# Another order of query matmuls and expert sums on TensorE in a PEER layer

**Profiler page.** The page is one execution under the profiler, slowest core; times in us unless marked ns, Lnnn a source line. Parts: engine busy times, 40 slices in busy tenths (PEclk is TensorE's granted clock), DMA queues, the critical chain, the costliest instruction groups (busy, mean ns, idle before and its releaser), DMA issues.

```text
span 3353.0 us, 35264 instructions
## 1 busy us (share of the span) xinstructions
PE 2449.4 (73%) x12383; PEld 1739.5 (52%) x12383; DVE 2109.7 (63%) x4440; ACT 937.2 (28%) x1488; POOL 1047.8 (31%) x1060
## 2 busy tenths in 40 slices
PE   4997555545544998555445533899999999999998
PEld 3755222222111865322222200679888987997797
DVE  6965766657664975776767664665555556556654
ACT  2411111001101520110111000554455445545543
POOL 0102666666664100666666665010000001000100
PEclk9998677767665999766667765889999999999999
DMA  8764999999998872999999999525543542555253
GB/s 317 283 223 150 376 386 389 375 370 369 346 370 331 316 282 70 365 387 395 387 392 361 346 377 360 180 87 188 188 151 126 196 142 101 188 190 176 101 184 130
DMA packets 311815, 892.92 MB, mean 266 GB/s; under 512 B 22424, under 2 KB 31616, under 8 KB 311552
## 3 DMA queue, kind: packets, MB, share of 16 engines
q0 software_dynamic: 147456, 536.94, 41.4%
q1 hardware_dynamic: 164224, 354.32, 29.6%
HBM read 890.13 MB, written 1.05 MB: 266 GB/s over the span
## 4 chain that ended last, share of the span: by engine, by line
PE 48%; issue 16%; POOL 15%; DVE 10%; another core or an unknown queue 5%; DMA 4%; ACT 2%; SPq 0%; DVEq 0%; POOLq 0%; ACTq 0%; PEld 0%
PE lin L776 8%; PE lin L778 8%; PE lin L777 8%; POOL proj L2494 8%; POOL vbuf L2507 4%; POOL ring L2507 3%; PE lin L746 3%; PE psS L1022 3%; PE lin L1069 2%; DVE proj L2172 2%; DMA proj<-in_expert_u,eidx 2%; PE psT L778 2%; PE psT L777 2%; PE psS L777 2%
## 5 line engine op out<-in xcount | busy, mean ns | idle before, releaser
L2172 DVE CUSTOM_DVE_ANT_0 proj<-proj,psT 128x1024 f32<-128x1024 f32 x512 | 605.2, 1219 | 205.4 <-DMA proj<-in_expert_u,eidx 125.5
L1732 DVE TENSOR_TENSOR weights_split<-ring,weights_split 128x1024 fp32r<-128x1024 f32 (+1 forms) x360 | 431.7, 1207 | 376.1 <-ACT weights_split L1516 373.1
L2494 POOL DMA_INDIRECT proj<-in_expert_u,eidx x512 | 484.1, 945 | 547.3 <-DVEq L2146 317.0
L1516 ACT ACTIVATE weights_split<-ring 128x1024 fp32r<-128x1024 f32 (+1 forms) x376 | 391.5, 1046 | 467.7 <-PE lin L778 291.6
L1069 PE MATMUL lin<-ring,rowb 128*32 128x512 f32 x896 | 248.3, 816 | 208.8 <-issue 140.1
L2543 POOL TENSOR_TENSOR weights_split<-ring,weights_split 128x1024 fp32r<-128x1024 f32 x16 | 37.9, 2379 | 999.7 <-ACT weights_split L1516 999.7
L1069 PE MATMUL lin<-vbuf,rowb 128*32 128x512 f32 x1024 | 205.0, 846 | 193.5 <-issue 117.6
L776 PE MATMUL lin<-weights_split,xT_high 128*128 128x512 f32 (+1 forms) x736 | 296.3, 403 | 16.8 <-issue 8.2
L2507 POOL DMA_INDIRECT vbuf<-in_expert_v,pT x256 | 241.1, 942 | 195.5 <-remote 93.1
L1022 PE MATMUL psS<-xT,ring 128*128 128x256 f32 x1024 | 278.3, 439 | 28.8 <-issue 12.8
L778 PE MATMUL lin<-weights_split,xT_high 128*128 128x512 f32 (+1 forms) x736 | 289.5, 393 | 0.0
(11 more groups left out here) (286 smaller groups left out, 5088.3 us busy)
## 6 DMA issues: line engine op xcount, KB each, us to landing
ring<-in_mlp_w_up SPq DMA_DIRECT2D x32, 2048.0 KB
ring<-in_mlp_w_down SPq DMA_DIRECT2D x32, 2048.0 KB
ring<-in_w_in SPq DMA_DIRECT2D x16, 2048.0 KB
ring<-in_w_query SPq DMA_DIRECT2D x16, 2048.0 KB
vbuf<-in_ada_w SPq DMA_DIRECT2D x12, 2048.0 KB, 12.0
ring<-in_diff_w_in SPq DMA_DIRECT2D x12, 2048.0 KB
ring<-in_ada_w SPq DMA_DIRECT2D x8, 2048.0 KB, 15.0
ring<-in_moba_w_in SPq DMA_DIRECT2D x6, 2048.0 KB
```

What stands on the lines that cost most here:

```text
L1516: act.activation(part(p, 0, kind, w), raw_piece(slot, p, kind, w), ACT.Copy).then_inc(hi_ready, 1)
L1732: dve.tensor_tensor(part(p, 1, kind, w), raw_piece(slot, p, kind, w), part(p, 0, kind, w).bitcast(F32), ALU.subtract).then_inc(lo_ready, 1)
L2172: dve.tensor_tensor_reduce(ubuf[:, n % GB, :], ubuf[:, n % GB, :], x_row, 1.0, 0.0, ALU.mult, ALU.add, hdot[:, cb, k:k + 1]).then_inc(h_re ...
L2494: pool.indirect_dma_start(out=ubuf[:, (16 * cb + k) % GB, :], out_offset=None, in_=table["u"], in_offset=bass.IndirectOffsetOnAxis(ap=eidx ...
```

**Starting point.**

- median of three runs: 3351.41 us (3349.57 to 3354.77)
- the profiled execution: 3354.77 us, span 3353.0 us, granted clock 0.839
- PE busy: 2449.4 us, 73%
- DVE busy: 2109.7 us, 63%
- POOL busy: 1047.8 us, 31%
- DMA, gathers (queue 0): 536.94 MB, 41.4% of 16 engines' span
- DMA, other loads (queue 1): 354.32 MB, 29.6%

**Reference program.**

```python
def peer_ffn(xm, w_query, sub_keys, expert_u, expert_v):
    # TOKEN_BLOCK 128, 8 heads, 128 keys a side, top 16 of 16384 experts
    def one_block(xblk):
        q = (xblk @ w_query).reshape(B, TOKEN_BLOCK, N_PEER_HEADS, 2, SUBKEY_DIM)
        s = jnp.einsum('bthpd,hpnd->bthpn', q, sub_keys).astype(jnp.float32)
        vals, idx = lax.top_k(s, PEER_TOPK)
        cand = (vals[..., 0, :, None] + vals[..., 1, None, :]).reshape(...)
        top_s, pos = lax.top_k(cand, PEER_TOPK)
        eidx = jnp.take_along_axis(cand_idx, pos, axis=-1)
        g = jax.nn.softmax(top_s, axis=-1).astype(xblk.dtype)
        u = expert_u[eidx]
        h = jnp.einsum('btd,bthkd->bthk', xblk, u)
        act = jax.nn.gelu(h, approximate=False) * g
        return jnp.einsum('bthk,bthkd->btd', act, expert_v[eidx])
```

**Patch.** The order of TensorE's instructions in `expert_sum` of the asked pairs. Query parts 0 and 1 move from ahead of the wait for the weight columns to behind the sums of set 0, and parts 2 and 3 from behind set 0 to behind set 1, where the key scores follow them. No other engine's program is changed.

```diff
@@ expert_sum
                     cb = NT * j + t
                     c = (h - j) * 2 + cb
-                    if asked:
-                        query_rows(h + 2, j, 0)
-                        query_rows(h + 2, j, 1)
                     wait_loop(pe, wst_ready, c + 1)
                     for s in range(NSET):
                         if s == 2 and ahead:
@@
                         elif s == NSET - 1:
                             mm.then_inc(last_sum, 1)
-                        if asked and s == 0:
-                            query_rows(h + 2, j, 2)
-                            query_rows(h + 2, j, 3)
-                        if asked and s == 1:
-                            key_scores(h + 2)
+                        if asked and s < 2:
+                            query_rows(h + 2, j, 2 * s)
+                            query_rows(h + 2, j, 2 * s + 1)
+                            if s == 1:
+                                key_scores(h + 2)
```

**Forecast.** The DMA engines were taken as the bound: five troughs of 4.9 us would be worth 24 us, of which half to two thirds, 13 us, was taken, giving 3338 us, 8 times in 10 between 3316 and 3360.

**Effect.** The edit cost 0.8% of the run time.

The changed kernel took 3374.47 us (median of three, 3372.70 to 3376.47) against 3351.41 us: ratio 1.008, 95% interval 1.0059 to 1.010. It is slower. The forecast was 3338 us. Each ratio here is taken over the executions in the usual state alone, while a median also counts the rare far slower one (3738.64 and 5297.46 us in two of the experiments), so a ratio can differ a little from the quotient of two medians.

The account below looks back on a forecast made before the run.

Parts of the forecast that it names:

- sets 0 and 1 come earlier: TensorE's sums: set 0 goes ahead of 10 us of query rows, set 1 ahead of 8.62 us of parts 2 and 3.
- GpSimd's waits of 7 to 8 us go: GpSimd's late gathers: five waits for sums, 27.2 us in all, the longest 7.9 us, should go with earlier releases.
- the delay of sets 2 and 3 stays an exception: Where VectorE's columns come later, hidden query rows of 7 to 10 us move behind set 0, delaying sets 2 and 3.
- That DMA bounds the stage: Expert-row gathers: DMA share about 1.0 in most stretches of the loop, falling only where GpSimd stops issuing gathers.
- its dips: DMA share falls to 0.54 in a slice against about 1.03, 4.9 us; five such troughs would be worth 24 us.
- That an earlier set 0 is worth its waits: Set 0 released ahead of 10 us of query rows; GpSimd's next gather had started 7.79 us late at 658.52.
- That set 1 comes earlier by the parts moved behind it: Set 1 goes ahead of the 8.62 us of query parts 2 and 3, so its release comes earlier.
- The way to a slower kernel: Most of 12 changed places lose cover and release sets 2 and 3 later: 3369 us; chance of slower 0.18.
- the 1.5 us a place: Loss reaching the DMA engines from each of most of the 12 changed places, in the slower case of 3369 us.
- That VectorE was the later one: TensorE's wait for weight columns at 745.84: VectorE later by 1.94 us, so set 0 moves nowhere there.

**Why the prediction was wrong.**

**Main cause.** The step that failed is the one on which the forecast rests: that sets 0 and 1 come earlier, GpSimd's waits of 7 to 8 us go, and the delay of sets 2 and 3 stays an exception. In the 12 pairs of a head and a token block in which TensorE also does query work (`asked=True`), the change lets TensorE reach the expert sums of sets 2 and 3 about 11 us later (mean end of the key scores: 47.7 us behind the start of the key transposes that open such a pair, against 36.9), and GpSimd, which may gather a set again only when it has been summed, waits for them: 60.8 us for the late sets in the changed kernel and none before, 96.5 us for all sums against 27.2. With only the key scores taken from ahead of sets 2 and 3 to behind them, the changed kernel took 1.0003 (0.9982 to 1.0024) of the time of before; without that it took 1.0052 (1.0033 to 1.0072) when measured again, 1.008 at first. The same move in the order of before gave 0.998 (0.9966 to 0.9995), so part of that gain, some 0.2 points, may have been there before the change. The mean start of sets 2 and 3 behind the transposes goes with the time: 34.4 us with the key scores last in the order of before, 37.1 us in the kernel before, 41.4 us with the key scores last in the changed order, 47.7 and 48.5 us in the two measurements of the changed kernel.

Three parts make the lateness. TensorE's wait for the weight columns, 3.6 to 4.0 us in most of these pairs, has no query rows under it any more; the order of before with only that wait put first cost 1.0023. ScalarE's copy of parts 2 and 3 lies bare ahead of the key scores, which is 2.6 us of the lateness on the mean; moving only these parts cost 1.0023. The rest, 4 to 5 us by subtraction, lies in longer stretches in which TensorE's matmuls come singly. The two costs of 0.23% must not be added up to the whole: moving only parts 0 and 1 behind set 0 cost 1.0119, more than the whole change, as all four parts then stood ahead of set 1 and GpSimd waited up to 17.2 us for the sums of the first two sets.

**That DMA bounds the stage: not borne out.** The prediction read a DMA share of about 1.0 as the bound, and its dips as the only losses. With v rows half as long, a quarter of the gathered bytes less, and a DMA share of 0.80 to 0.87 in place of 0.92 to 1.00, the changed kernel still took 3364.85 us in one execution, about 11 us less than when it was measured again. A floor near the measured time is GpSimd's own issue: 32 gathers a pair at 1.24 us are 39.7 us, and a pair took 46.4 us in the kernel before (695.9 us between the first and the last of 16 weight transposes of a layer). The DMA engines were busy almost all of that time as well (0.93 to 1.00 in stretches of 100 us), which hid it. That the issue is what paces the stage is not shown, as no run had fewer gathers, and GpSimd's waits called remote (149.6 us) stay unexplained. The Trainium skill (DMA: Bandwidth & Descriptors, "SWDGE vs HWDGE vs iDMA") says that for DMAs issued from GpSimd "a Q7 core runs C++ to compute the descriptor bytes"; the traces fit that, with 0.94 us of GpSimd a gather whether a row is 4 KB or 2 KB.

**That an earlier set 0 is worth its waits: sized wrong.** Set 0 was summed 11.6 us earlier (10.3 us behind the key transposes against 21.9), as foreseen. But GpSimd comes to set 0 of the next pair about 22 us behind the key transposes (658.9 in the changed kernel, where they began at 636.8), so the mean release of before was already about in time, and most of the 11.6 us is slack. Of the waits for sums in the kernel before, 27.2 us in five places were all there was to win.

**That set 1 comes earlier by the parts moved behind it: wrong.** It came 1.6 us earlier on the mean (31.4 against 33.0), not 8. In the changed kernel the stretch in which TensorE's matmuls come singly, with 1 to 3 us called issue between them, did not stay where it was. It moved from set 0 into parts 0 and 1 or into set 1, so taking work from ahead of set 1 did not buy the time of that work.

**The way to a slower kernel was named, and priced closely, but given 0.18.** The prediction said that the hidden query rows would move behind set 0, that sets 2 and 3 would be released later, and that the key scores would lose the set 1 sums that covered ScalarE's copy; its price was 3369 us, and 3374.47 us was measured. The price came out near partly by luck, as the 1.5 us a place behind it was read from no row. What failed here is the weighing. That VectorE was the later one was taken for a special case, on one row of the kernel before (1.94 us at 745.84). In that kernel 10 us of query rows stood under the wait, so it showed in only a few of the 12 pairs; in the changed kernel it shows in all of them, as 3.6 to 12.5 us of idle time ahead of set 0. And the copy was priced at the 1.92 us of sums that covered it, while it started 12.4 us behind the matmuls it waits for in the pair at 636.8, and 11.6 us behind them in two more.

**What stays open.** Why ScalarE's copy is late in some pairs. In two places looked at it came 3 to 5 us after GpSimd had stopped issuing (GpSimd stopped at 683.6, the copy of parts 2 and 3 started at 686.9 in the changed kernel; in the kernel before GpSimd stopped at 650.7 and the copy of parts 0 and 1 started at 656.0, with TensorE's matmuls at full pace from 655.8). That is a coincidence in time and was not tested by a run; the halved v rows show only that a full set of DMA engines is not needed for it. The Trainium skill (Runtime: NRT & Kernel Launch, "Instruction fetch mechanics") says that a sequencer fetches its next block of instructions over a DMA queue of its own while it runs the present one; no run here tests whether that supply is what comes late, and in the changed kernel's profile the instruction queues moved no packet between 651 and 693 us, around the late copy.

**What to carry to other kernels.**

When an in-order engine hands back several buffers in turn, set the time of each hand-back beside the time at which the other engine asks for it; making earlier one that is already in time buys nothing, and the work moved behind it delays the later ones. Work that stands ahead of a wait may be filling it, and a trace in which it does so shows no idle time there: ask when the waited-for event came, not how long the engine stood. And before calling DMA the bound of a gather stage, multiply the gathers by the issuing engine's time for one.

**What was not expected of the hardware.**

A gather's cost to GpSimd did not depend on its bytes: 0.94 us for 128 rows of 4 KB or of 2 KB. ScalarE started a copy 12.4 us after the matmuls it waits for in the changed kernel, and 15.1 us after them in the kernel before (640.9 to 656.0), with no other instruction of its own in between. And TensorE, inside a set whose first matmuls had run, issued single matmuls over 10 to 20 us in most asked pairs, at DMA shares of 0.93 to 1.03 in the changed kernel and of 0.76 to 0.92 with the shorter rows.
